# The seam between attention output, second norm and second feed-forward: factor applied late, products begun tile by tile

## What was changed

It computes x times the gain without the second norm's factor, feeds that to gate and up, and multiplies the factor (`rinv_x`) into the results: DVE does the gate, GpSimd the up. The sum of squares of the new x moves to PE behind the first tiles of the gate and up products. Four w_out products, and gate and up of the first two column tiles, each do their first 6 of 8 tiles as these become ready (`begin`). Sums of squares of `out` and `down2` are added with a lag of two products instead of all behind the last. The norms' elementwise work runs in quarters (two of 8 tiles), the output is stored in four parts from two queues, and the w_out results are taken from PSUM by one DVE reduction instead of an ACT copy and a DVE addition. Rows of h get 24 more columns (which makes room for `rinv_x`), the scratch for dynamic DMAs is halved, and in the first feed-forward two things are moved: when raw weight chunks are given free, and when the unit that precedes GpSimd's sums is split.

```diff
-NTX = NT + 8
+NTX = NT + 32
...
+SUMS_LAG = 4
...
-    s += lagged("out") + [("own_norms", 0)]
+    square, total = (lambda kind, m, name=name: [(name, kind, m)] if 0 <= m < KD else [] for name in ("own_square", "own_sum"))
+    lagged = lambda kind: sum((([(kind, m)] if m < KD else []) + square(kind, m - 1) + total(kind, m - 2)
+                               for m in range(KD + 2)), [])
+    s += [("begin", "out")] + lagged("out") + [("own_norms", 0), ("begin", "ffn")]
...
+BEGUN = {"out": [("out", m) for m in range(4)], "ffn": [(kind, f) for f in range(2) for kind in ("gate2", "up2")]}
+BEGUN_STEPS = BEGUN["out"] + BEGUN["ffn"]
+BEGUN_TILES = 6
+NORM_PARTS = [slice(2 * n, 2 * n + 2) for n in range(4)]
...
-    return next(u.n for s, u in WIN_UNIT.items() if s[3] == 6 and n in PRODUCTS[s].chunks) + 1
+    step = next(s for s in WIN_UNIT if s[3] == 0 and n in PRODUCTS[s].chunks)
+    last_read = 4 + PRODUCTS[step].chunks.index(n)
+    return WIN_UNIT[step[:3] + (last_read,)].n + 1
...
-            place = max(place, u.freed + 1)
+            sums_follow = isinstance(u.what, tuple) and u.what[3] == 3 and steps[u.freed + 1][0] == "down1"
+            place = max(place, u.freed + 1 + (SUMS_LAG if sums_follow else 0))
...
-            sp.wait_ge(on_x, 4)
-            sp.dma_start(A["y_t"].rearrange("(k p) t -> p k t", p=P), x_own[:, :, :]).then_inc(S("y_out"), 16)
-            sp.wait_ge(S("y_out"), 16)
+            for part in (0, 2):
+                out_part(sp, part)
+            sp.wait_ge(y_out, 16 * 4)
...
+                    pool.tensor_tensor(up2[:, f % 4, :], up2[:, f % 4, :], rinv_x[:, :], ALU.mult).then_inc(up2_scaled, 1)
...
-                    for n, gain, post in own_kinds(step[1]):
-                        if not post:
-                            for k in range(KD):
-                                act.wait_ge(on_x, 1 + k // (KD // 2))
-                                act.activation(sq_own[:, k, :], x_own[:, k, :], ACT.Square).then_inc(on_sq, 1)
...
+                    for part, at in enumerate(NORM_PARTS):
+                        act.wait_ge(on_x, part + 1)
+                        for k in range(at.start, at.stop):
+                            last = act.activation(h4[:, k, 0, :], x_own[:, k, :], ACT.Copy, scale=gains[:, 4, k:k + 1])
+                        last.then_inc(on_hi, 1)
+                    for at in (slice(0, KD // 2), slice(KD // 2, KD)):
+                        act.activation(sq_own[:, at, :], x_own[:, at, :], ACT.Square).then_inc(on_sq, 1)
...
-                    dve_add_half(dve, step, y_f[:, step[1], :], (half_in, 2 * KD + step[1] + 1))
+                    both = product(dve, step, 2 * NO).rearrange("p (a c) -> p c a", a=2)
+                    dve.tensor_reduce(y_f[:, step[1], :], both, AX.X, ALU.add).then_inc(emptied["dve"], 1)
...
+                    for part, at in enumerate(NORM_PARTS):
+                        t = y_f[:, at, :]
+                        dve.tensor_tensor(t, t, rinv_o[:, :].unsqueeze(1).broadcast_to([P, 2, NO]), ALU.mult).then_inc(on_post, 1)
+                        dve.wait_ge(on_post, 4 * n + part + 1)
+                        dve.tensor_tensor(x_own[:, at, :], x_own[:, at, :], t, ALU.add).then_inc(on_x, 1)
+                        if n == 0 and part:
+                            low(part - 1)
...
+                    dve.tensor_tensor(g2[:, f % 4, :], g2[:, f % 4, :], rinv_x[:, :], ALU.mult).then_inc(g2_scaled, 1)
...
+                elif kind == "begin":
+                    for one in BEGUN[step[1]]:
+                        pe_ready(pe, one)
+                    for k in range(BEGUN_TILES):
+                        if step[1] == "out":
+                            pe.wait_ge(z_ready, k + 1)
+                            rhs = lambda n: z_hl[:, n, :, :]
+                        else:
+                            pe.wait_ge(h4_ready, k // 2 + 1)
+                            rhs = lambda n: h4[:, n, :, :]
+                        for one in BEGUN[step[1]]:
+                            pe_own(pe, one, KD, rhs, P, n0=k, n1=k + 1)
+                    if step[1] == "ffn":
+                        pe.wait_ge(emptied["dve"], PRODUCTS[OWN_FREED[1]].empty)
+                        for k in range(KD):
+                            pe.wait_ge(on_sq, KD + 1 + k // (KD // 2))
+                            last = pe.matmul(own_sum(1), ones[:, :], sq_own[:, k, :], start=(k == 0), stop=(k == KD - 1))
+                        last.then_inc(on_sum, 1)
...
-    nc = bacc.Bacc("TRN2", target_bir_lowering=False, num_devices=CORES, dynamic_dma_scratch_size=4096)
+    nc = bacc.Bacc("TRN2", target_bir_lowering=False, num_devices=CORES, dynamic_dma_scratch_size=2048)
```

More of the change, by code:

```diff
@@ L259, in schedule @@
     s += [("gated", KD - 2), ("gated", KD - 1)]
-    lagged = lambda kind: sum(([(kind, m)] + ([("own_square", kind, m - 1)] if m else []) for m in range(KD)),
-                              []) + [("own_square", kind, KD - 1)]
-    s += lagged("out") + [("own_norms", 0)]
+    square, total = (lambda kind, m, name=name: [(name, kind, m)] if 0 <= m < KD else [] for name in ("own_square", "own_sum"))
+    lagged = lambda kind: sum((([(kind, m)] if m < KD else []) + square(kind, m - 1) + total(kind, m - 2)
+                               for m in range(KD + 2)), [])
+    s += [("begin", "out")] + lagged("out") + [("own_norms", 0), ("begin", "ffn")]
     for f in range(F_TILES + 2):
@@ L684, in build @@
         x_own = t6("x_own", [P, KD, NO], F32)
-        root_o, rinv_o = t6("root_own", [P, NO], F32), t6("rinv_own", [P, NO], F32)
+        root_o, rinv_o, rinv_x = (t6(n, [P, NO], F32) for n in ("root_own", "rinv_own", "rinv_new_own"))
         pc = Place(CONST0, end)
@@ L901, in pe_win, with pe_own @@
             last.then_inc(mm_done, 1)
-        def pe_own(pe, step, tiles, rhs, width, off=0, c=0, first=True, end=True, k0=0, part=False):
+        def pe_own(pe, step, tiles, rhs, width, off=0, c=0, first=True, end=True, k0=0, part=False, n0=0, n1=None):
             stationary = weights(step, width, off, c)
-            for n in range(tiles):
+            n1 = tiles if n1 is None else n1
+            whole = n0 == 0 and n1 == tiles
+            for n in range(n0, n1):
                 (hi, lo), both = stationary(n), rhs(k0 + n)
                 pe.matmul(bank_of(step, 2 * NO).rearrange("p (a c) -> p a c", a=2), hi, both,
-                          start=(first and n == 0), stop=False)
+                          start=(first and n == 0), stop=False, skip_group_check=not whole)
                 last = pe.matmul(bank_of(step, NO), lo, both[:, 0, :], start=False,
-                                 stop=(end and n == tiles - 1))
+                                 stop=(end and n == tiles - 1), skip_group_check=not whole)
+            if n1 < tiles:
+                return
             if part:
@@ L1291, in build @@
             "squares", "sums", "roots", "recips", "normed", "x", "high", "h_ready"))
-        OWN_FREED = [("out", 0), ("out", 1), ("down2", 0)]
-        on_scaled, on_post = S("own_scaled"), S("own_post_normed")
-        OWN_HALVES = [slice(0, KD // 2), slice(KD // 2, KD)]
+        OWN_FREED = [("out", 0), ("out", 7), ("down2", 0)]
+        on_scaled, on_post, y_out = S("own_scaled"), S("own_post_normed"), S("y_out")
+        g2_scaled, up2_scaled = S("own_gate_scaled"), S("own_up_scaled")
         def own_sum(n):
@@ L1305, in act_own_square @@
             if n and m == 0:
-                act.wait_ge(on_sum, n)
+                act.wait_ge(on_sum, 2)
             if m == 0:
@@ L1310, in act_own_square, with out_part @@
             act.activation(y_f[:, m, :], y_f[:, m, :], ACT.Copy, scale=gains[:, gain, m:m + 1]).then_inc(on_scaled, 1)
-        def own_kinds(n):
-            return [(0, 3, True), (1, 4, False)] if n == 0 else [(2, 5, True)]
+        def out_part(eng, part):
+            eng.wait_ge(on_x, 4 + part + 1)
+            at = NORM_PARTS[part]
+            eng.dma_start(A["y_t"].rearrange("(k p) t -> p k t", p=P)[:, at, :], x_own[:, at, :]).then_inc(y_out, 16)
         lf_z_done, az_done, ez_done, l1_done, lf_done, lfm_done, cum_done, nct_done, nc_hi, nc_done, lf_out = (
@@ L2054, in _ @@
                     f = step[1]
+                    pool.wait_ge(on_rinv, 2)
+                    pool.wait_ge(emptied["dve"], PRODUCTS["up2", f].empty)
+                    pool.tensor_tensor(up2[:, f % 4, :], up2[:, f % 4, :], rinv_x[:, :], ALU.mult).then_inc(up2_scaled, 1)
                     pool.wait_ge(g2_done, f + 1)
-                    pool.wait_ge(emptied["dve"], PRODUCTS["up2", f].empty)
+                    pool.wait_ge(up2_scaled, f + 1)
                     if f >= 4:
@@ L2263, in _ @@
                     act.activation(z_hl[:, m, 0, :], m_t[:, m % MERGE_SLOTS, 0, :], ACT.Copy).then_inc(z_hi_done, 1)
-                elif kind == "out":
-                    act_low_half(act, step, y_f[:, step[1], :], half_in)
                 elif kind == "own_square":
@@ L2269, in _ @@
```

(82 more changed lines are left out.)

## The program it belongs to

```python
def rmsnorm(x, g):
    y = xf * lax.rsqrt(jnp.mean(jnp.square(xf), axis=-1, keepdims=True) + EPS)
    return y * g

def half_ffn(x, pre_g, post_g, w_gate, w_up, w_down):
    h = rmsnorm(x, pre_g)
    u = jax.nn.silu(h @ w_gate) * (h @ w_up)
    return x + 0.5 * rmsnorm(u @ w_down, post_g)
...
x = half_ffn(x, ffn1...)
h = rmsnorm(x, mix_pre_g)
...   # attention A and B on h
y = (g_a * (o_a @ w_proj_a) + g_b * (o_b @ w_proj_b)) @ w_out
x = x + rmsnorm(y, mix_post_g)
x = half_ffn(x, ffn2...)          # D_MODEL 1024, D_FF 2816
```

## The kernel as it stood

| what | value |
|---|---|
| three runs, us | 1338.46, 1343.48, 1420.03 (median 1343.48) |
| profiled execution, its own time | 1332.45 us |
| its span on the slowest core | 1330.6 us |
| span of the 8 cores | 1321.2 to 1330.6 us |
| mean granted TensorE clock of the cores | 0.955 to 0.965 |
| PE busy | 1233.1 us, 93% of the span |
| DVE busy | 793.2 us, 60% |
| ACT busy | 541.0 us, 41% |
| GpSimd (POOL) busy | 280.8 us, 21% |

### Profiler output for the unedited kernel

The page is one execution under the profiler, slowest core; times in us unless marked ns, Lnnn a source line. Parts: engine busy times, 40 slices in busy tenths (PEclk is TensorE's granted clock), DMA queues, the critical chain, the costliest instruction groups (busy, mean ns, idle before and its releaser), DMA issues. The chain is left out here.

```text
span 1330.6 us, 17464 instructions; the slowest of 8 cores (1321.2 to 1330.6 us)
## 1 busy us (share of the span) xinstructions
PE 1233.1 (93%) x6574; PEld 1046.2 (79%) x6574; DVE 793.2 (60%) x1239; ACT 541.0 (41%) x998; POOL 280.8 (21%) x300
## 2 busy tenths in 40 slices
PE   2999999999999999999989999999999897779997
PEld 1778877777778787787878798778887786769997
DVE  5676535554646465555547896756444484667874
ACT  3533443131313132222235755534333343567773
POOL 4601223141312223231320001000031351401100
PEclk9899999999999999999999999989998977779999
DMA  7221102121212121211134252323143645447882
GB/s 216 71 80 48 33 33 84 34 91 40 66 48 70 48 69 48 81 33 64 63 127 159 64 96 73 105 82 103 51 107 108 174 148 198 165 136 233 287 270 67
DMA packets 42543, 135.45 MB, mean 102 GB/s; under 512 B 7745, under 2 KB 11530, under 8 KB 41340
## 3 DMA queue, kind: packets, MB, share of 16 engines
q1 hardware_dynamic: 31568, 111.17, 25.8%
q0 software_dynamic: 5472, 11.85, 3.3%
q10 hardware_dynamic: 5420, 11.31, 3.2%
HBM read 131.92 MB, written 5.91 MB: 104 GB/s over the span
## 5 line engine op out<-in xcount | busy, mean ns | idle before, releaser
L792 DVE TENSOR_TENSOR w_lo<-w_raw,w_hi 128x1024 fp32r<-128x1024 f32 (+2 forms) x243 | 259.1, 1079 | 116.1 <-ACT w_hi L784 114.1
L784 ACT ACTIVATE w_hi<-w_raw 128x1024 fp32r<-128x1024 f32 (+2 forms) x243 | 214.0, 898 | 106.6 <-PE ps L867 75.2
L865 PE MATMUL ps<-h,w_hi 128*128 128x512 f32 (+3 forms) x464 | 181.4, 391 | 8.4 <-DVE w_lo L792 5.9
L867 PE MATMUL ps<-h,w_lo 128*128 128x512 f32 (+3 forms) x464 | 179.7, 387 | 0.0
L866 PE MATMUL ps<-h,w_hi 128*128 128x512 f32 (+3 forms) x464 | 179.4, 387 | 0.0
L792 DVE TENSOR_TENSOR w_lo<-factor_sums,w_hi 128x512 fp32r<-128x512 f32 x72 | 49.8, 692 | 164.5 <-ACT w_hi L784 164.3
L898 PE MATMUL ps<-block,w_hi 128*128 128x512 f32 x288 | 114.1, 396 | 7.9 <-DVE product_sums L1018 7.9
L784 ACT ACTIVATE w_hi<-factor_sums 128x512 fp32r<-128x512 f32 x72 | 44.3, 625 | 175.7 <-PE ps L867 92.3
L900 PE MATMUL ps<-block,w_lo 128*128 128x512 f32 x288 | 113.6, 395 | 0.0
L899 PE MATMUL ps<-block,w_hi 128*128 128x512 f32 x288 | 113.2, 393 | 0.0
L865 PEld LDWEIGHTS ps<-h,w_hi 128*128 128x128 f32 x464 | 87.9, 189 | 30.5 <-DVE w_lo L792 9.2
(11 more groups left out here) (373 smaller groups left out, 2683.9 us busy)
## 6 DMA issues: line engine op xcount, KB each, us to landing
w_raw<-w_chunks SPq DMA_DIRECT2D x203, 512.0 KB, 4.5
x_again<-x_t ACTq DMA_DIRECT2D x4, 1024.0 KB, 8.9
x_quarter<-x_t ACTq DMA_DIRECT2D x3, 1024.0 KB, 16.5
w_raw<-w_chunks SPq DMA_DIRECT2D x8, 384.0 KB, 4.9
buf_b<-cache_b POOLq DMA_DIRECT2D x4, 512.0 KB, 3.7
h_scaled<-bias_rows POOLq DMA_DIRECT2D x14, 128.0 KB, 5.3
cache_rows<-cache_b ACTq DMA_DIRECT2D x4, 384.0 KB
x_quarter<-x_t SPq DMA_DIRECT2D x1, 1024.0 KB, 16.0
```

Of the source, the lines that this page charges most:

```text
L784: last = act.activation(dst(hi_of), src, ACT.Copy)
L792: last = dve.tensor_tensor(dst(lo_of), src, dst(hi_of).bitcast(F32), ALU.subtract)
L865: pe.matmul(out, hi, r_hi, start=(first and n == 0), stop=False, skip_group_check=not (first and end))
L867: last = pe.matmul(out, lo, r_hi, start=False, stop=(end and n == tiles - 1), skip_group_check=not (first and end))
```

## Timing with the edit

New time over old: 0.9751, so faster.

The kernel after takes 1307.01 us in the median of four runs (1305.99 to 1310.19). The ratio to the kernel before is 0.9751, 95% interval 0.9708 to 0.9794. Some executions of the kernel before had one slower die (its median of 1376.22 us holds them); the ratio leaves them out. It then rests on 1338.46 and 1343.48 us.

A forecast was written before the change was run, and what follows sets the result against it. At the seam and behind it, TensorE or a chain it waits for was taken as the bound. Terms 4.5 + 6 + 1.5 + 1 = 13 us, set against earlier runs' median of 1343, led to a forecast of 1328 us, range 1314 to 1340.

The forecast's parts named there:

- first feed-forward: From the first matmul on h to the first sum of squares: a gain of 0 to 3 us, say 1.
- seam: From the first projection (keys, values, attention) to the first gate product: forecast gains of 4.5 and 6 us.
- tail: Down products to the end: sums as products come spare part of 1.85 us, quartered store about 1; 1.5 us gain.
- first gap: 1158 to 1167 us, PE busy 3.90 of 9: four w_out products taking tiles as they come gain 4 to 5 us.
- second gap: Sum of squares' end (1185.0) to first gate product (1196.14): start 7.6 us earlier, less 1.85 for sums, gains 6 us.
- only the seam and the tail have something to give: Whole kernel: from 1200 us on PE is busy without a gap, so gains were sought only in these two places.
- The slow clock: Around the first gate product: the clock still falls there, 0.74 in that stretch before the change.
- The strongest rival: Gate and up: DVE falls behind, PE waits about 1 us in each of 22 steps; 1350 us, slower-by-over-2% chance 0.03.
- 17% more load: DVE in gate and up: 22 more small operations, 14 us over 82 us, against 19% idle; PE should stay the limit.

## Looking back

### Why the prediction was wrong: the gain was in a stretch it gave 1 us, and seam and tail gave 7 of 12

The forecast was 1328 us (1314 to 1340), with a chance of 0.83 for within 2%. Measured were 1307 us, ratio 0.9751. Its terms were 4.5 us for the first gap, 6 us for the second, 1.5 us for the tail and 1 us for the first feed-forward. They add up to 13 us, which from the median of 1343 us gives 1330 us. That base was itself high: in 21 later executions the kernel before took 1336 us in the median.

**The step that failed: "in the first feed-forward a gain of 0 to 3 us, say 1".** It measured 22.9 us (592.1 to 569.2 us, mean of the cores). This is the main cause of the outcome. 17.0 us of it are waits of TensorE that two small edits remove together. One makes the split of a weight unit that needs a sum of GpSimd four down products later; the other gives the place of a raw weight chunk free one or two units earlier. With both of them, and the rows of h as before, the stretch took 575.1 us and the waits fell from 18.1 to 0.9 us. Alone, the later split took it to 586.4 us and the earlier release to 581.5 us. The first wait arises in the queue of VectorE: a weight split that depends on a sum of GpSimd stood at its head, and VectorE idled 3.44 us while finished down products stood behind it. The second arises in the load: before the longest wait of TensorE (3.35 us) GpSimd stood for 6.06 us, waiting for a chunk whose place was given free one or two units later than needed. The other 5.9 us are pace. With rows of h 24 columns longer, matmuls on it start every 229.7 ns and not 232.7. With that layout alone 3.6 us were gained in the stretch, since the waits rose from 18.1 to 20.1 us, and no difference showed in the kernel's time (ratio 0.9988, 0.996 to 1.0015). The forecast argued this term from no row, and started from "only the seam and the tail have something to give". The page had this stretch at 90% busy or more in all of its slices but one. Yet the trace before lists the waits of TensorE there, on its slowest core 7.9 us in six waits and 5.0 us in seven, 12.9 us against 17.0 us that the two edits took away. The pace could not be read from that trace alone: it takes the comparison of matmul starts (232.7 and 229.7 ns), and the count in the same 100 us (424 and 439) holds it beside the waits.

The Trainium skill, "TensorE: Matmul & The Clock Gate", section "Back-to-back issue gap", puts an isolated matmul of 512 columns at 216 ns and a sustained stream at about 131 ns. The traces have 227 to 233 ns in all kernels, nearer the first; for this kernel the measured spacing decides.

**First gap (w_out products begun tile by tile): 4 to 5 us forecast, 1.3 us measured** (they end 35.6 us after the first projection, 36.9 before). The mechanism was right: with the sums of squares moved behind the last product they end at 30.7 us, 6.2 us earlier than before. What was missed is what else the change put there: the sum of squares of each w_out product, now added two products later. The begun products have only two tiles left, so the first sum came before its square was ready, and that square stood behind a table load of 1.28 us on ScalarE:

```profile
1146.76 1.28 ACT L1321 ACT_TABLE_LOAD   x1
1146.97 0.42 DVE L2514 TENSOR_REDUCE y_own<-ps 128x130 f32<-128x260 f32 x1
...
1148.16 0.30 ACT L1322 ACTIVATE sq_own<-y_own 128x130 f32<-128x130 f32 x1
...
1148.60 0.46 PE L2690 MATMUL ps<-sq_own,ones 128*128 128x130 f32 x2 [1.77 <-ACT sq_own L1322]
```

TensorE waited 2.8 us at three of these sums (1.77 and 0.56 us at the first two, 0.46 us at the last), and over the w_out products the granted clock was 0.90, where it was 0.99 with the sums behind the last product (mean of the cores). Moving them there brought the gate product forward by only 1.0 us, since the last results then wait for VectorE, which splits weights in between: from the last w_out product to the square root it took 5.7 us instead of 1.8.

**Second gap (norm in quarters, factor applied late): right.** The first gate product was forecast 7.6 us earlier after the end of the first sum of squares. From the square root that follows this sum to the first gate product the time fell from 11.47 to 3.83 us (mean of the cores), by 7.6 us. The start of that root, before and then after, on the slowest core of each:

```profile
1185.07 0.38 ACT root_own L2276
```
```profile
1161.59 0.38 ACT root_own L2287
```

From the last w_out matmul to the root it fell from 2.6 to 1.8 us, 0.8 us that the earlier sums gave. The second sum of squares, forecast at 1.85 us in the products behind, made gate and up 1.8 us longer (84.0 to 85.8 us). Its eight matmuls in the chain:

```profile
1173.91 1.84 PE ps L2678 x16
```

The slow clock stayed: 0.55 in the 6 us from the first gate product on, where before it was 0.50 for 4 us, in both kernels after TensorE had mostly stood still (busy 3.84 of 12 us before, 1.68 of 6 us after). The Trainium skill, "TensorE: Matmul & The Clock Gate", section "Part 1: The HAM clock gate", has the array at 1.2 GHz after idling and 2.4 GHz when busy. The trace agrees: pairs of matmuls every 0.43 us at 0.50 and every 0.23 us at 1.00.

**Tail: 1.5 us gain forecast, 1.0 us lost** (51.4 to 52.4 us from the first down product to the end). Four parts, in the mean of the cores. Down products with sums between them take 41.8 us, not 40.6. From the end of the last one to the square root it takes 1.65 us, not 1.88: behind the last product the chain waits for the last result and its square anyway, so the sums moved away from there saved 0.2 us and cost 1.2 us. The elementwise work in quarters took 3.3 us, where in halves it took 2.6. And from its end to the end of the kernel it took 4.0 us, not 4.7, so the store in quarters gave 0.7 us of the 1 us forecast. That size is not firm: the profiles with quarters have 3.8, 4.0 and 4.6 us there, those with the whole store 4.7 to 5.2 us. On the slowest the quarters landed late (KB each, median us from issue to landing):

```profile
y_t<-x_own SPq DMA_DIRECT2D x2, 130.0 KB, 3.5
y_t<-x_own ACTq DMA_DIRECT2D x2, 130.0 KB, 5.0
```

On core 4 the same two rows read 2.6 and 2.8 us. The whole store before landed in 4.0 us. By the Trainium skill, "DMA: Bandwidth & Descriptors", section "Anatomy of one DMA — SWDGE (gpsimd) path", a DMA has some 2 us that do not shrink with its size, beside its bytes at 436 GB/s. An estimate from that page's figures is 2.3 us for a quarter and 3.2 us for the whole; the traces here are above it, with 2.6 to 5.0 and 4.0 us.

**The strongest rival (VectorE falls behind in gate and up, 1350 us) did not come**, but it was near: VectorE is busy 39.22 of 40 us there, against 32.34, and TensorE still has 349 matmuls in 40 us (347 before). The forecast had 17% more load; it was 17% (6.9 of 40 us).

Together the terms behind the first projection come to 7.0 us: 1.3 and 8.5 us gained before the first gate product, 1.8 us lost in gate and up and 1.0 us in the tail. With the two edits of the first feed-forward taken back, the kernel after took 1326.14 us, ratio 0.9918 (0.989 to 0.9945): that is what seam, tail and layout are worth.

**Not foreseen, and open: 4.2 us more from the first sum of squares to the first projection.** This stretch took 420.2 us in the one profile of before and 422.7 to 425.7 us in all the others, also with the later split alone (422.7 us) and the earlier release alone (423.9 us), which act ahead of it and have neither the longer rows nor the new seam. So neither of the two is needed for it. Within one profile the cores differ there by more than that (416 to 424 us before). Whether the profile of before was a short one there by chance, no run tells.

### What to carry to other kernels

Where engines share one schedule of steps, look for a step whose input comes from a slower helper (here GpSimd's sum) at the head of the queue of the engine that also empties the banks: moving that one step later can be worth nearly as much as a redesign of the visible gap (5.7 us against 7.0 us here). Read the list of TensorE's waits of every stretch that the change touches before a term is put near nothing. Compare counts of matmuls per 100 us, not the busy share; waits of a few tenths of a us and a slower pace both pass for busy. Work moved off the end pays only where the chain would otherwise wait for that work alone: here sums placed between products cost 1.2 us and saved 0.2 us, and the faster pace gave 3.6 us with the waits there and 5.9 us without them.

### What the hardware showed that was not expected

The pace of back-to-back fp32 matmuls of 512 columns changed when the rows of h were made 24 columns longer: on h with rows of 4128 bytes 232.7 ns, with rows of 4224 bytes 229.7 ns, at the same granted clock of 1.00; on block sums, which lie behind h and are moved by 1536 bytes, 228.3 and 226.9 ns. The scratch size does not matter (232.8 ns with the smaller one and short rows). In the kernel's layout the split weights lie ahead of h, and all buffers of the other engines behind h moved too. Whether the address of the moving operand does it, and which property of it, was not tried.

The same four small stores, two from each of two queues, landed in 2.6 and 2.8 us (medians of each queue) on one core and in 3.5 and 5.0 us on another.
